# Softmax sums of the first attention: eight small columns inverted ahead of the spreading, in place of a 128x512 reciprocal behind it

### Which function is being tuned?

```python
def forgetting_attention_mixer(h, w_q, w_o, k, v, log_f_cum):
    q = (h @ w_q).reshape(b_sz, t_len, FOX_HEADS, FOX_HD).transpose(0, 2, 1, 3)
    scale = FOX_HD ** -0.5
    for blk in range(t_len // FOX_QBLOCK):          # 4 blocks of 128 queries
        s0, e = blk * FOX_QBLOCK, (blk + 1) * FOX_QBLOCK
        s = jnp.einsum("bhqd,bhkd->bhqk", q[:, :, s0:e], k[:, :, :e]) * scale
        s = s + log_f_cum[:, :, s0:e, None] - log_f_cum[:, :, None, :e]
        p = jax.nn.softmax(jnp.where(mask, s, -jnp.inf), axis=-1)
        outs.append(jnp.einsum("bhqk,bhkd->bhqd", p, v[:, :, :e]))
    o = jnp.concatenate(outs, axis=2)
    return o.transpose(0, 2, 1, 3).reshape(b_sz, t_len, FOX_WIDTH) @ w_o
```

### Which lines change?

The 8 columns of sums of a pair are inverted by DVE into a new small tile `ri`, one step earlier (m % 4 == 0). POOL spreads `ri` in place of `rs`, and waits for that inversion in place of the exponentials. TensorE turns as before. DVE copies the turned tile out of PSUM at the place where it inverted it.

```diff
-                self.nm, self.rs = stat(4), stat(2 * len(self.macros))
+                self.nm, self.rs, self.ri = stat(4), stat(2 * len(self.macros)), stat(2 * len(self.macros))
...
             def dve_inverse(self, p):
                 v = nc.vector
+                v.wait_ge(sem("fx_exp"), 8 * p + 8)
+                v.reciprocal(self.ri[:, 8 * p:8 * p + 8], self.rs[:, 8 * p:8 * p + 8]).then_inc(sem("fx_ri"), 1)
+
+            def dve_spread(self, p):
+                v = nc.vector
                 v.wait_ge(sem("fx_sums"), p + 1)
-                v.reciprocal(fri[:, :], PS[:, self.outs[(p + 1) % 2], :]).then_inc(sem("fx_inv"), 1)
+                v.tensor_copy(fri[:, :], PS[:, self.outs[(p + 1) % 2], :]).then_inc(sem("fx_inv"), 1)
...
+                    if m % 4 == 0 and m >= 4:
+                        self.dve_inverse(m // 4 - 1)
                     if m % 4 == 1 and m > 4:
-                        self.dve_inverse(m // 4 - 1)
+                        self.dve_spread(m // 4 - 1)
                     if m % 4 == 2 and m > 4:
                         self.dve_final(m // 4 - 1)
-                self.dve_inverse(FP - 1)
+                self.dve_spread(FP - 1)
                 self.dve_final(FP - 1)
...
             def pool_rows(self, p):
                 e = nc.gpsimd
-                e.wait_ge(sem("fx_exp"), 8 * p + 8)
+                e.wait_ge(sem("fx_ri"), p + 1)
                 if p:
                     e.wait_ge(sem("fx_sums"), p)
-                e.tensor_copy(frs.rearrange("p i r d -> p (i r) d"), bt(self.rs[:, 8 * p:8 * p + 8], [P, 8, FD])).then_inc(sem("fx_rows"), 1)
+                e.tensor_copy(frs.rearrange("p i r d -> p (i r) d"), bt(self.ri[:, 8 * p:8 * p + 8], [P, 8, FD])).then_inc(sem("fx_rows"), 1)
```

### Where does the old version spend its time?

One profiled execution on the slowest core, in us unless ns is written; L12 is line 12 of the kernel. 1 busy time (PEld: TensorE's weight loads), 2 busy tenths in 40 slices (PEclk: granted clock), 3 DMA queues, 4 the chain that ended last, 5 costly groups with the idle time before them and its releaser, 6 DMA issues.

```text
span 1721.5 us, 23535 instructions
## 1 busy us (share of the span) xinstructions
PE 1680.0 (98%) x9382; PEld 1404.0 (82%) x9382; DVE 607.1 (35%) x1168; ACT 652.1 (38%) x988; POOL 688.3 (40%) x538
## 2 busy tenths in 40 slices
PE   6999999999999999999988999999999999999999
PEld 6787889898888888887855798888888887887887
DVE  3459235430100011521167250010011445788661
ACT  4654525442222222523245352222222545553651
POOL 3524233334444455353421334444455433453002
PEclk9999899999999999999999999999999999999999
DMA  5222120422222222322210023222322232222001
GB/s 196 74 74 74 51 74 25 160 75 98 93 102 95 105 88 95 118 98 74 87 61 2 27 73 121 97 97 97 122 89 93 92 122 98 74 74 98 26 1 49
DMA packets 23426, 144.99 MB, mean 84 GB/s; under 512 B 3504, under 2 KB 4272, under 8 KB 7344
## 3 DMA queue, kind: packets, MB, share of 16 engines
q1 hardware_dynamic: 23344, 143.83, 23.7%
HBM read 141.72 MB, written 2.10 MB: 84 GB/s over the span
## 4 chain that ended last, share of the span: by engine, by line
PE 66%; issue 14%; POOL 10%; DVE 6%; ACT 2%; DMA 1%; POOLq 0%; SPq 0%; ACTq 0%; DVEq 0%
POOL wlo L2797 10%; PE PS L452 5%; PE PS L454 5%; PE PS L453 5%; PE PS L485 4%; PE PS L343 4%; PE PS L338 4%; PE PS L346 4%; PE PS L486 4%; PE PS L487 4%; PE PS L961 2%; PE PS L466 2%; PE PS L467 2%; PE PS L468 2%; PE PS L1642 2%
## 5 line engine op out<-in xcount | busy, mean ns | idle before, releaser
L2797 POOL TENSOR_TENSOR wlo<-wraw,whi 128x512 fp32r<-128x512 f32 (+1 forms) x476 | 628.0, 1351 | 902.2 <-ACT whi L145 902.2
L145 ACT ACTIVATE whi<-wraw 128x2048 fp32r<-128x2048 f32 (+1 forms) x119 | 225.7, 1896 | 237.6 <-PE PS L346 181.0
L452 PE MATMUL PS<-hT_hi,whi 128*128 128x512 f32 x704 | 274.0, 389 | 0.0
L453 PE MATMUL PS<-hT_lo,whi 128*128 128x512 f32 x704 | 273.9, 389 | 0.0
L454 PE MATMUL PS<-hT_hi,wlo 128*128 128x512 f32 x704 | 273.9, 389 | 0.0
L1544 DVE TENSOR_TENSOR act_sb<-sil,PS 128x512 f32 x44 | 30.3, 688 | 428.6 <-ACT sil L1519 428.6
L1519 ACT ACTIVATE sil<-PS 128x512 f32<-128x512 f32 x44 | 26.4, 599 | 355.3 <-PE PS L454 335.5
L452 PEld LDWEIGHTS PS<-hT_hi,whi 128*128 128x128 f32 x704 | 132.2, 188 | 27.8 <-issue 0.6
L454 PEld LDWEIGHTS PS<-hT_hi,wlo 128*128 128x128 f32 x704 | 132.2, 188 | 27.6
L453 PEld LDWEIGHTS PS<-hT_lo,whi 128*128 128x128 f32 x704 | 132.2, 188 | 27.2
L485 PE MATMUL PS<-whi,hT_hi 128*128 128x512 f32 (+2 forms) x288 | 112.3, 390 | 0.1
(11 more groups left out here) (409 smaller groups left out, 3069.5 us busy)
## 6 DMA issues: line engine op xcount, KB each, us to landing
wraw<-wpack SPq DMA_DIRECT2D x125, 1024.0 KB, 4.9
gain<-gains SPq DMA_DIRECT2D x10, 512.0 KB, 6.5
x_sb<-x SPq DMA_DIRECT2D x8, 512.0 KB, 6.6
out<-x_sb SPq DMA_DIRECT2D x3, 512.0 KB, 2.6
csb<-consts SPq DMA_DIRECT2D x1, 704.0 KB, 13.7
out<-x_sb SPq DMA_DIRECT2D x2, 256.0 KB, 2.0
vh<-vecs SPq DMA_DIRECT2D x1, 96.0 KB, 6.3
small<-vecs SPq DMA_DIRECT2D x1, 80.0 KB, 12.4
```

The lines of the kernel that those rows point to most:

```text
L145: act.activation((whi[q % 2] if static is not None else hi_of_slot(n))[:, w], wraw[q % 2][:, w], ACT.Copy).then_inc(w_hi, 1)
L452: nc.tensor.matmul(o, whi[q][w], hT_hi[:, k, :], start=(k == 0), stop=False)
L453: nc.tensor.matmul(o, whi[q][w], hT_lo[:, k, :], start=False, stop=False)
L2797: p.tensor_tensor(lo[:, a:b], wraw[q][:, a:b], hi[:, a:b].bitcast(F32), ALU.subtract).then_inc(w_lo, 1)
```

### How long did it take before?

| | us |
|---|---|
| median of 3 runs | 1722.93 |
| the profiled execution, its own time | 1723.35 |
| its span in the trace | 1721.5 |
| PE busy | 1680.0 (98%) |
| DVE busy | 607.1 (35%) |
| ACT busy | 652.1 (38%) |
| POOL busy | 688.3 (40%) |
| DVE reciprocals `fri<-PS`, 8 of them, from 876.1 to 964.0 us | 3.352 each |

### What happened to the run time?

The kernel now needs 0.82% less time.

The changed kernel took 1708.93 us (median of 5 runs, 1705.5 to 1710.62), the kernel before 1721.78 us in the same measurement. The ratio is 0.9918, with a 95% interval of 0.9902 to 0.9933: about 14 us less, by the interval 11.5 to 17. The two medians lie 12.9 us apart. The profiled execution of the changed kernel, 1710.62 us, is the slowest of its five.

A forecast was written before the change was run, and what follows sets the result against it. DVE's order of work was taken to bound each pair in the first attention, TensorE everything after. 7 x 1.8 = 12.6 us, less a little for meeting POOL, gave 12 us off 1722.9: 1711 us, range 1707.5 to 1717.

The forecast's parts named there:

- both waits: First attention, each pair: TensorE waits 1.11 us for the reciprocal and 0.80 us for ScalarE's copy, pushed back by the late maximum.
- DVE's 2.7 us: DVE time freed per pair by a 0.69 us copy replacing the 3.35 us reciprocal; about 1.8 us becomes time.
- 0.80 us wait: TensorE's wait later in each pair for ScalarE's copy, delayed by the late maximum; nearly all was to go.
- the wait behind them: TensorE's 0.24 us wait behind the transposes of the sums, for an earlier copy; it takes up POOL's delay.
- The way to the slower side: Small inversion and DVE-POOL-TensorE hand-overs cost over 2 us, losing 7 x 0.5 us net: 1726 us; chance of slower 0.04.
- 0.6 us off: Taken from the 12.6 us sum, leaving 12 us, for POOL's spreading meeting TensorE's transposes of the sums.
- seven equal terms: TensorE's seven waits for the reciprocal, 1.8 us gained with each, 12.6 us; the eighth is hidden behind the output projection.

### Why was the prediction right, and what it sized too small?

The prediction was 1711 us, 12 us less than before, with 1707.5 to 1717 as its range; measured were 1708.93 us and, by the ratio of 0.9918, 14 us less. In what follows, TensorE makes the scores of a block of queries, turns (transposes) their exponentials and multiplies them with the values; the period of a pair of heads is the time from its turning of the sums to the next pair's.

**What bounds a pair of heads.** Forecast: DVE's 3.35 us reciprocal stands between two row maxima, and TensorE waits twice in each pair because of it. This held, and is the main cause of the outcome: the operation at that place is now a copy of 0.69 us, and both waits are gone. With the long reciprocal put back into the changed kernel at its old place, all else left changed (the division then drops out of the result), the kernel took 1722.31 us (ratio to before 0.9999, 0.9983 to 1.0014). With only the copy put in its place in the kernel before, and no inversion at all, it took 1707.55 us (0.9914, 0.9887 to 0.9941). The period of a pair goes with it: 11.90 us in both traces with the long operation at its old place, 9.85 to 9.86 in the three that have copies there.

**Two waits, not one.** Forecast: both the wait of the value matmuls for the bank that DVE reads, and the late maximum. With the reciprocal moved behind the next maximum, so that the maximum was early, the kernel before became slower, 1742.57 us (ratio 1.0111, 1.0084 to 1.0139). TensorE then stood 2.93 us for the bank in each pair in place of 1.11 and 0.80 us, and its granted clock fell behind each of these waits; the period was 14.98 us, of which the clock took 2.86 us in the pair read closely. So this other order did not help; DVE has to let go of the bank earlier.

**How much of DVE's 2.7 us is time.** Forecast: not all of it, since the scores of the next maximum end later than the copy; TensorE gets back its own idle time, 1.8 us per pair. The mechanism was right and the term too small: the period fell by 2.04 us. The whole 0.80 us wait went, where the forecast took most of it, and each of the two waits cost 0.07 us more than its idle time. From the eight transposes to the values the starts lay 2.20 us apart and now 1.02, which is 1.18 for a wait shown as 1.11; from the second half of the scores to the next turning 1.43 and now 0.56, which is 0.87 for a wait shown as 0.80. The 0.07 us is what TensorE's groups overlap in the rows when nothing is waited for: the eight transposes begin at 900.10 and are recorded with 1.09 us, yet the values begin at 901.12. That DVE's time does not count as long as TensorE's scores cover it is shown by a second, useless copy of the same size behind the first: the period stayed at 9.86 us and the time did not grow (1706.92 us).

The time of the copy is 0.686 us in the changed kernel, as the row before let one expect. The Trainium skill, in "VectorE: DVE Perf Modes", section "First, the fixed hardware budget", says that the reciprocal is an iterated division in the pipe; the trace agrees that it is the dearer operation for the same tile, 3.35 us against 0.69.

**What is added.** Forecast: 0.15 us for the small inversion, 0.1 or 0.2 us of delay to the transposes of the sums, taken up by the wait behind them. The inversion took 0.19 us. The delay is only 0.02 us, since POOL's spreading ends just as TensorE comes to the transposes: from the scores to them it is 1.32 us in the changed kernel and 1.30 us with POOL early. The wait behind them went from 0.24 to 0.22 us, so it did take this up. The way to the slower side, over 2 us for the hand-overs, was far off. The forecast took 0.6 us off for this; it cost nothing that can be measured.

**The last pair.** The sum had seven equal terms and nothing else. The last step, from the seventh to the eighth turning of the sums, fell by 17.26 - 13.75 = 3.51 us, 1.47 more than the period did. This is TensorE's clock. In the kernel before, the four transposes behind the 0.80 us wait of that pair and the sixteen value matmuls after them ran at the low clock; in the changed kernel (the last two rows) they ran at the full one:

```profile
953.25 1.11 PE L1799 MATMUL PS<-csb,fp 128*128 128x128 f32 x4 [0.80 <-ACT fpt L1873]
954.29 1.98 PE L1810 MATMUL PS<-fpt,FV 128*64 128x128 f32 x16
...
941.96 0.66 PE L1799 MATMUL PS<-csb,fp 128*128 128x128 f32 x4
942.54 1.09 PE L1810 MATMUL PS<-fpt,FV 128*64 128x128 f32 x16
```

From this turning to the output projection it was 2.95 us before (953.25 to 956.20) and is 1.61 now (941.96 to 943.57), which is 1.34 of the 1.47 us. The windows around that place (stretch, us, busy us of PE, PEld, DVE, ACT and POOL with their instructions, granted clock, DMA share, GB/s), first of the kernel before, then of the changed kernel with the long operation put back, then of the changed kernel:

```profile
948.00:953.00 5.00, 3.11 (x24) 1.81 (x22) 4.67 (x9) 2.48 (x8) 0.00 (x0) 1.00 0.00 0
953.00:957.00 4.00, 3.75 (x23) 3.01 (x24) 1.31 (x5) 1.89 (x6) 1.83 (x2) 0.57 0.01 4
```

```profile
948.00:952.00 4.00, 2.10 (x16) 1.13 (x14) 3.67 (x9) 1.98 (x6) 0.00 (x0) 0.97 0.00 0
952.00:954.00 2.00, 1.99 (x14) 1.67 (x16) 1.07 (x3) 1.65 (x5) 0.00 (x0) 0.50 0.00 0
```

```profile
936.00:940.00 4.00, 3.79 (x34) 2.42 (x31) 2.76 (x10) 1.84 (x6) 1.84 (x2) 1.00 0.00 0
940.00:944.00 4.00, 4.00 (x38) 2.75 (x37) 2.46 (x8) 3.11 (x10) 0.00 (x0) 1.00 0.00 0
```

In both traces with the two waits the granted clock fell behind those of the last pair (0.57 and 0.50), and the last step took 17.26 and 17.23 us. In the three traces without them (the changed kernel, the copy alone, the two copies) it stayed at 1.00 there, and the step took 13.73 to 13.77 us. The Trainium skill, in "TensorE: Matmul & The Clock Gate", section "What's actually happening", says that the clock is gated by how busy TensorE has been; the traces agree, most plainly with the reciprocal behind the maximum, where 2.93 us of waiting are followed by 0.50. That the shorter waits brought the low clock of the last pair is argued from two traces against three, and not shown: the six pairs before it have the same waits and a clock of 1.00. At the head of the attention, from 860 to 876 us, where all six kernels do the same work, the clock was 0.89 in three traces (before, changed, long operation put back) and 1.00 in the other three, so it also differs from one execution to the next. Whether the last pair is hit in every execution these traces don't settle.

**Whether it reaches the end.** Forecast: yes, as TensorE bounds all that follows. The eighth turning of the sums begins 12.7 us earlier and the span is 12.7 us shorter; nothing was given back. By the traces the attention itself gained 7 x 2.04 + 1.47 = 15.8 us, 3.8 us more than the 12 us forecast: 1.7 from the period, 1.5 from the clock and 0.6 that had been taken off. The two profiled executions show only 12.7 us of it, because the profiled execution of the changed kernel came 3.0 us later to the attention, for the most part from lower granted clock in stages that the change does not touch. The 14 us of all runs lie between the two.

### What carries over to other kernels?

Invert the small thing before it is spread: a reciprocal cost 4.9 times a copy on the same 128x512 tile (3.35 against 0.69 us), and 0.19 us on eight columns. Read what it is worth from the idle time of the engine that bounds the stage, not from the time that the cheaper operation frees: 2.7 us of DVE gave 2.04 us per pair, and once the next operation waits for TensorE's scores, 0.69 us more on DVE are free. Look for both things that a long operation holds, the engine's next work and the bank that it reads, since moving it can free one and lengthen the other.

### What did the runs show of the hardware?

- A wait of TensorE cost more than its idle time in the profile: 1.18 us for 1.11 and 0.87 for 0.80.
- DVE operations that stand ready behind each other begin closer than their durations: two copies of 0.68 us began 0.61 us apart, and the maximum behind them 0.59 us later.
- After 2.93 us of waiting TensorE's granted clock stood at 0.50 for over 6 us in one pair of heads, and this cost the pair 2.86 us, about as much as the wait. It fell behind all seven such waits, though not for equally long (the next pair took 14.42 us in place of 15.71).
- The same work at the same place had a granted clock of 0.89 (860 to 876 us) in three traces and of 1.00 in three others.
